# Attention projections of a two-stage decoder step: plain F32 on modulated activations, against three F32R terms on one shared, split activation

**Profiler page.** How to read it: one execution, slowest core, us unless ns; L and a number is a source line. 1 busy time by engine, 2 the same in 40 slices (tenths; PEclk the granted TensorE clock), 3 DMA queues, 4 the chain that set the end, 5 groups by cost and what they waited for, 6 DMA issues and landing times. The chain is left out here.

```text
span 1890.3 us, 33046 instructions
## 1 busy us (share of the span) xinstructions
PE 1668.3 (88%) x10523; PEld 1334.3 (71%) x10523; DVE 727.8 (39%) x1323; ACT 725.8 (38%) x1308; POOL 233.0 (12%) x375
## 2 busy tenths in 40 slices
PE   4599999999999959699898988989989799898698
PEld 3378989988988859566575665756666566665598
DVE  5517637537446443413215133151231512315421
ACT  2424243243243141344345343454434443445411
POOL 0010100100100000022030220301203112030000
PEclk7699989979989879899999999999999999999799
DMA  8532241231330253323121230222302213031143
GB/s 292 187 95 63 61 135 56 85 120 46 93 112 24 70 170 91 125 81 102 31 69 56 67 89 12 84 60 62 94 8 85 63 56 101 7 88 52 35 125 91
DMA packets 129198, 157.95 MB, mean 84 GB/s; under 512 B 13442, under 2 KB 104097, under 8 KB 129130
## 3 DMA queue, kind: packets, MB, share of 16 engines
q0 software_dynamic: 23776, 73.46, 13.2%
q1 hardware_dynamic: 94410, 70.54, 12.3%
q10 hardware_dynamic: 10944, 12.98, 2.0%
HBM read 127.33 MB, written 29.59 MB: 83 GB/s over the span
## 5 line engine op out<-in xcount | busy, mean ns | idle before, releaser
L1411 PE MATMUL at_psP<-B,w 128*128 128x352 f32 x768 | 239.4, 468 | 16.1 <-ACTq L1577 16.1
L1411 PEld LDWEIGHTS at_psP<-B,w 128*128 128x128 f32 x768 | 147.0, 194 | 98.5 <-issue 23.8
L1396 POOL DMA_DIRECT2D at_vc<-in_cache_v x256 | 137.9, 539 | 275.5 <-issue 275.5
L1122 PE MATMUL op_ps<-op_G_high,op_w_high 128*128 128x352 f32 x384 | 127.3, 331 | 30.1 <-DVE op_G_low L1192 25.6
L599 PE MATMUL gl_psP<-Hh,gl_w_high 128*128 128x352 f32 x384 | 131.9, 343 | 1.8 <-ACT gl_low L785 1.4
L1420 PE MATMUL at_psP<-w,B 128*128 128x128 f32 (+1 forms) x1152 | 132.4, 275 | 0.0
L1420 PEld LDWEIGHTS at_psP<-w,B 128*128 128x128 f32 (+1 forms) x1152 | 129.6, 183 | 2.7
L599 PE MATMUL gl_psP<-Hh,gl_w_low 128*128 128x352 f32 x384 | 128.1, 334 | 0.0
L599 PE MATMUL gl_psP<-Hl,gl_w_high 128*128 128x352 f32 x384 | 128.1, 334 | 0.0
L1122 PE MATMUL op_ps<-op_G_low,op_w_high 128*128 128x352 f32 x384 | 125.3, 326 | 0.0
L1122 PE MATMUL op_ps<-op_G_high,op_w_low 128*128 128x352 f32 x384 | 125.3, 326 | 0.0
(11 more groups left out here) (264 smaller groups left out, 3147.3 us busy)
## 6 DMA issues: line engine op xcount, KB each, us to landing
at_kc<-in_cache_k SPq DMA_DIRECT2D x256, 64.0 KB, 1.9
at_vc<-in_cache_v POOLq DMA_DIRECT2D x256, 64.0 KB, 2.2
w<-in_w_in_a POOLq DMA_DIRECT2D x24, 512.0 KB, 7.2
gl_wm<-in_ada_w_b POOLq DMA_DIRECT2D x24, 512.0 KB, 4.6
gl_wm<-in_ada_w_kv POOLq DMA_DIRECT2D x16, 512.0 KB, 6.4
su_w<-in_ada_w_a POOLq DMA_DIRECT2D x6, 1024.0 KB, 10.4
su_w<-in_ada_w_a SPq DMA_DIRECT2D x6, 1024.0 KB, 14.5
scr_xT<-B ACTq DMA_DIRECT2D x1, 4224.0 KB, 19.4
```

The lines of the kernel that those rows point to most:

```text
L1122: mm = nc.tensor.matmul(ps[:, u % 2, 0:THIRD], ws[:, b, k, :], thirds(gs[:, k, :])[j], start=(k == 0 and n == 0), stop=(k == KC - 1 and n ...
L1396: pool.dma_start(vc[:, bass.ds(n, 1), :], A["cache_v"][bass.ds(page, 1), :, bass.ds(i, 1), :].rearrange("n p h d -> p (n h) d")).then_inc( ...
L1411: mm = nc.tensor.matmul(psP[:, unit % 2, 0:THIRD], w[name][:, k, :], thirds(src[:, k, :])[unit % 3], start=(k == 0), stop=(k == KC - 1))
```

**Starting point.**

| | before |
|---|---|
| median of three runs | 1898.99 us (1894.92 to 1906.2) |
| profiled execution, its own time | 1891.95 us |
| span of the profile | 1890.3 us |
| granted TensorE clock, mean of the span | 0.93 of full speed |
| TensorE (matmul) busy | 1668.3 us, 88%, 10523 instructions |
| VectorE busy | 727.8 us, 39%, 1323 instructions |
| ScalarE busy | 725.8 us, 38%, 1308 instructions |
| `at_psP<-B,w` 352 columns (q, k) | x768, 239.4 us |
| `at_psP<-B,at_w_z` 352 columns (z) | x384, 114.9 us |
| `at_psP<-w,B` 128 columns (v) | x1152, 132.4 us |

**Computes.**

```python
def ada_mod(x, c, g, w_ada, b_ada, n):          # c is one vector for the prompt, one per sample
    parts = split(silu(c) @ w_ada + b_ada, n)   # shift, scale, ...
    return rms_norm(x, g) * (1.0 + parts[1]) + parts[0], parts[2:]

def shared_kv(x, c, ...):
    h, _ = ada_mod(x, c, g_kv, ...)
    k = rms_norm((h @ w_k).reshape(..., 8, 2, 64), g_k)
    v = (h @ w_v).reshape(..., 8, 128)

def diff_block(x, c, attend, lam, ...):
    h, (gate,) = ada_mod(x, c, norm_b, ...)
    q, z = split(h @ w_in, [1024])
    q = rms_norm(q.reshape(..., 8, 2, 64), g_q)
    o = rms_norm(attend(q, lam), g_sub) * (1.0 - lam_init)   # softmax(map 1) - lam * softmax(map 2), ALiBi, causal;
    return x + gate * ((o * silu(z)) @ w_out)                # samples also read 512 cached keys and values
```

**Modification.** The normed activation is no longer copied into two modulated ones. Its 1024 prompt columns are split once into a high and a low F32R part, Xh and Xl, in the place of B1 and B2. The prompt's scale is multiplied into each head's weights as they are split: ScalarE writes the high part, VectorE the low part. A projection of the prompt is then two halves of 512 columns, 24 F32R matmuls each (high by high, low weight by high, high weight by low). The 32 sample columns, modulated as before, and the prompt's shift as a 33rd are multiplied in plain F32 with the unsplit weights; the product of the shift is added as the bias of ScalarE's copy out of PSUM. v is now made like k, with channels on the partitions, and turned by nine transposes. The stage `normed` goes; its loads move into the output projection's block, its VectorE work into the attention block. The sample columns and the first half of the next head's k move ahead into the end of the head before. ScalarE loads one table that has both logarithm and exponential at three places. Buffers: z shares q's weight buffer, v shares k's, and the split k and v weights lie in one half of the score buffer S. VectorE's loop over the heads now goes through `over_heads` as the others' do.

The diff, cut to its core:

```diff
+            acc = K["B1"][:, KC - 1, :]
             sq = K["B1"][:, 2:4, :]
             rs = acc
             ps = c.enter_context(nc.psum_tensor("no_ps", [P, 4, 512], F32))
             norm = Norm(nc, K, K["B2"], rs, sq, acc, ps, [(K["B1"], M_B + 8, M_B), (K["B2"], M_KV + 8, M_KV)], 1)
-            out_proj(nc, A["w_out_a"], SCR["xT"], SCR["x1T"], K["B2"], M_A + 16, K, 0, norm, SCR["G"].rearrange("(k p) t -> p k t", p=P))
-            normed(nc, A, K, norm, tmp)
+            out_proj(nc, A["w_out_a"], SCR["xT"], SCR["x1T"], K["B2"], M_A + 16, K, 0, norm, SCR["G"].rearrange("(k p) t -> p k t", p=P),
+                     follow=((A["w_in_b"], "at_w_q_in"), (A["w_k"], "at_w_k_in")))
         attention(nc, A, OUT, K, norm)
         out_proj(nc, A["w_out_b"], SCR["x1T"], None, K["B1"], M_B + 16, K, 1, OUT=OUT)
...
+
+            @block.gpsimd
+            def _(pool):
+                for b, (then, name) in enumerate(follow):
+                    pool.wait_ge(s_lo, tile_split(KC - 2 + b))
...
-def normed(nc, A, K, norm, tmp):
...
-        w = {"q": K["w0"], "k": K["w1"], "z": tile("w_z", [P, KC, P])}
-        w["v"] = w["q"]
-        qT, kT, zs, rs = (tile(n, [P, T]) for n in ("qT", "kT", "zs", "rs"))
+        w = {"q": K["w0"], "z": K["w0"], "k": K["w1"], "v": K["w1"]}
+        qT, kT, zs = (tile(n, [P, T + 1]) for n in ("qT", "kT", "zs"))
...
-        th = wT[:, 0, 0:2 * THIRD].rearrange("p (a t) -> p a t", a=2)
+        split0 = tile("w_split", [P, 2, KC, P], F32R)
+        split1 = nc.alloc_sbuf_tensor_at("at_w_split1", [P, 2, KC, P], F32R, offset=S_at)
+        wh, wl = ({"q": x[:, n], "z": x[:, n], "k": y[:, n], "v": y[:, n]} for n, (x, y) in enumerate(((split0, split1),) * 2))
+        slot = lambda t: (t + 1) % 2
+        HALF = TP // 2
+        halves = lambda ap: [ap[:, HALF * j:HALF * (j + 1)] for j in range(2)]
+        th, ths = halves(wT[:, 0, :]), wT[:, 1, 0:TS]
...
-        hk, hb, G, ident, ones, vec = K["B2"], K["B1"], K["G"], K["ident"], K["ones"], K["vec"]
+        x, G, ident, ones, vec, mod = K["B2"], K["G"], K["ident"], K["ones"], K["vec"], K["mod"]
+        Xh, Xl = (nc.alloc_sbuf_tensor_at("at_x_" + n, [P, KC, T], F32R, offset=K[b + "_at"])[:, :, 0:TP] for n, b in (("high", "B1"), ("low", "B2")))
+        OF = {"k": (0, M_KV), "v": (0, M_KV), "q": (1, M_B), "z": (1, M_B)}
+        BEFORE = KC + 1 + 6 * HA + KC
...
-                def load_weights(name, i, used):
-                    pool.wait_ge(s_proj, i * UNITS + used)
+                def load_weights(name, i, used, split):
+
+                    pool.wait_ge(s_proj, used)
+                    pool.wait_ge(s_lo, split)
                     apart(pool, passed["pool"])
                     pool.dma_start(w[name][:], wd[name][:, :, bass.ds(i * P, P)]).then_inc(s_w[name], 16)
...
+                    load_weights("v", i, i * UNITS + (UNITS + 4), split_no("k", i))
+                    if not last:
...
                 pe.sem_inc(s_spv, 1)
-                def project(name, i, unit, src):
-
+                def project_samples(name, i, of, unit):
+
+                    pe.wait_ge(s_w[name], i * 16 + (16 * of + 16))
                     pe.wait_ge(s_pfree, i * UNITS + unit + 1)
                     for k in range(KC):
-                        mm = nc.tensor.matmul(psP[:, unit % 2, 0:THIRD], w[name][:, k, :], thirds(src[:, k, :])[unit % 3], start=(k == 0), stop=(k == KC - 1))
...
-                                                  start=(k == 0), stop=(k == KC - 1))
+                def project(name, i, of, unit, first=False):
+
+                    j = unit % 3 - 1
+                    pe.wait_ge(s_lo, split_no(name, i) + 4 * of)
+                    pe.wait_ge(s_pfree, i * UNITS + unit + 1)
+                    steps = [(k, n) for n in range(2) for k in range(KC)] + [(k, 2) for k in range(KC)]
+                    for r, (k, n) in enumerate(steps):
+                        if first and n == 2:
+                            pe.wait_ge(s_lo, BEFORE - KC + k + 1)
+                        mm = nc.tensor.matmul(psP[:, unit % 2, :], (wh, wl, wh)[n][name][:, k, :], halves((Xh, Xh, Xl)[n][:, k, :])[j],
+                                              start=(r == 0), stop=(r == 3 * KC - 1))
...
+
+                    def turn_v(r):
+                        lo, hi = GROUPS[r]
+                        pe.wait_ge(s_vt, 3 * i + (2, 3, 1)[r])
+                        if r:
+                            pe.wait_ge(s_v, 3 * i + r)
+                        for t in range(lo, hi):
+                            n = P if t < NT else TS
+                            part = vT[r][:, (t - lo) * P:(t - lo) * P + n] if t < NT else bv[:, 0:TS]
+                            mm = nc.tensor.transpose(psO[0:n, (t - lo) * P:(t - lo + 1) * P], part, ident[:])
+                        mm.then_inc(s_vops, 1)
...
-                    project("k", i, 3, hk)
-                    project("k", i, 4, hk)
+                    project("k", i, 0, 5)
+                    project_samples("z", i, 0, 6)
                     pe.wait_ge(s_ors, i + 1)
                     squares(0)
-                    project("k", i, 5, hk)
-                    pe.wait_ge(s_w["z"], 16 * (i + 1))
-                    for unit in range(6, 9):
-                        project("z", i, unit, hb)
+                    project("z", i, 0, 7)
+                    project("z", i, 0, 8)
                     pe.wait_ge(s_rs, 2 * i + 1)
                     squares(1)
-                    pe.wait_ge(s_w["v"], 16 * (i + 1))
-                    project_v(0, i)
+                    project_samples("v", i, 0, 9)
+                    project("v", i, 0, 10)
                     pe.wait_ge(s_qn, 2 * i + 2)
                     turn_k(0)
-                    project_v(1, i)
+                    scores(0)
+                    project("v", i, 0, 11)
                     turn_k(1)
-                    scores(0)
-                    project_v(2, i)
...
                     if not last:
-                        pe.wait_ge(s_w["q"], 16 * (i + 2))
-                        project("q", i, UNITS, hb)
+                        project_samples("q", i, 1, UNITS)
+                        pe.wait_ge(s_smin, 2 * SH * i + 2)
+                        project("q", i, 1, UNITS + 1)
...
@@ -1539,7 +1557,7 @@
                         mm = nc.tensor.matmul(psW[0:TS, at + NPG * SG * SL:at + (NPG + 1) * SG * SL], SS[:, h, PAST:PAST + TS], combr[:, h, :], start=True, stop=True)
                     mm.then_inc(s_wsps, 1)
                     if not last:
-                        project("q", i, UNITS + 1, hb)
...
                     if not last:
-                        project("q", i, UNITS + 2, hb)
+                        project_samples("k", i, 1, UNITS + 3)
...
                     pe.wait_ge(s_osq, i + 1)
                     pe.wait_ge(s_smin, 2 * SH * (i + 1))
                     for j in range(3):
                         mm = nc.tensor.matmul(psS[:, j, 0:THIRD], ones[:], thirds(sq)[j], start=True, stop=True)
                     mm.then_inc(s_oss, 1)
...
                     b = done(i, unit)
-                    A_(thirds(dst[:])[unit % 3], psP[:, b, 0:THIRD], ACT.Copy).then_inc(s_qk, 1)
+                    if unit % 3 == 0:
+                        A_(dst[:, TP:T + 1], psP[:, b, 0:TS + 1], ACT.Copy).then_inc(s_qk, 1)
+                    else:
+                        A_(halves(dst[:, 0:TP])[unit % 3 - 1], psP[:, b, :], ACT.Identity, bias=dst[:, T:T + 1]).then_inc(s_qk, 1)
                     act.wait_ge(s_qk, 6 * i + (unit if unit < 6 else unit - UNITS + 6) + 1)
...
+                def high(name, i, of=0):
+
+                    act.wait_ge(s_w[name], i * 16 + (16 * of + 16))
+                    for k in range(KC):
+                        last = A_(wh[name][:, k, :], w[name][:, k, :], ACT.Copy, scale=mod[:, OF[name][1] + 8 + k, 0:1])
+                    last.then_inc(s_hi, 1)
+
...
+
...
+                            A_(th[unit - 7], psP[:, b, :], ACT.Tanh, scale=0.5, bias=zs[:, T:T + 1]).then_inc(s_pfree, 1)
+
+                    def value_out(unit):
+
+                        b = done(i, unit)
+                        if unit == 9:
+                            A_(bv[:], psP[:, b, 0:TS + 1], ACT.Copy).then_inc(s_vt, 1)
+                        else:
+                            A_(vT[unit - 10], psP[:, b, :], ACT.Identity, bias=bv[:, TS:TS + 1]).then_inc(s_vt, 1)
+                        act.wait_ge(s_vt, 3 * i + (unit - 9) + 1)
...
-                        A_(v[0:n, lo:hi, :].rearrange("p a d -> p (a d)"), psP[0:n, b, 0:(hi - lo) * P], ACT.Copy).then_inc(s_v, 1)
-                        act.wait_ge(s_v, 3 * i + r + 1)
-                        act.sem_inc(s_pfree, 1)
                         act.wait_ge(s_kops, 3 * i + r + 1)
                         A_(ko[0:n, lo:hi, :].rearrange("p a d -> p (a d)"), psW[0:n, 0:(hi - lo) * P], ACT.Copy).then_inc(s_ko, 1)
...
+                        act.wait_ge(s_vops, 3 * i + r + 1)
```

(150 more changed lines are left out.)

76 lines of the change are left out of this document (48 added, 28 removed).

**Outcome.** Change in run time: -3.2%.

The kernel takes 1839.44 us (median of four runs, 1835.14 to 1841.56), against 1896.95 us for the kernel before in its four runs (1894.73 to 1906.2). The ratio is 0.9683, 95% interval 0.9655 to 0.971: 57.5 us less. The profiled executions differ by 50.4 us only: the one of before, 1891.95 us, was among the fastest of its kernel, and the one of after, 1841.56 us, was the slowest of its four. What follows compares their spans, 1890.3 and 1839.9 us.

What follows compares the result with a forecast made beforehand. TensorE was taken to bound the attention stage: eight heads at 7.5 us gain 60 us, the start loses 10 us less some 2 us, so 52 us less, 1847 us, shaded to 1850 us, range 1825 to 1878 us.

Steps and rivals of the forecast that it cites:

- TensorE's time was the limit: Attention stage: TensorE's work stands back to back through the projections, with gaps only in the softmax part and at head seams.
- An F32R matmul on 512 columns takes 0.23 us: Prompt projections: in proportion from 0.16 us on 352 columns, 512 need about 0.23 us, so 48 matmuls need 11.0 us.
- The 33 columns cost 1.8 us per projection: Plain F32 part of each projection: 16 records set by their weight loads, about 0.12 us each, 1.8 us.
- A head gains 7.5 us, in all 60 us: Attention heads: 4.5 us for q, k and z, 0.8 us for v, 2.2 us for the filled wait; eight heads.
- The wait ahead of the sums over G: End of a head: TensorE's wait of 2.16 us there is filled by half a key projection.
- v gives back 1.5 us in a chain of copies: Value projection: of 3.6 us saved, nine transposes give back 1.3 us and the chain of 0.6 us copies about 1.5 us.
- 10 us are lost at the start, less 2 us: Attention stage start: subtractions and the first weight split lose 10 us, less some 2 us for a stage boundary and table load.
- Fewer table loads help little: ScalarE: fewer table loads help little; the only size given is within some 2 us for a stage boundary and a table load.
- the sum of the prediction: Whole kernel: 60 us gained over eight heads and the loss at the start sum to 52 us less, 1847 us.
- waits on splits: TensorE waiting for split weights: the forecast was shaded from 1847 us to 1850 us for these.

**Why the prediction was right, and where a step was off.**

The forecast was 1850 us, 1825 to 1878; measured were 1839.4 us. The main cause is the arithmetic of the prompt's projections: with them as plain F32 matmuls and all else as changed, the kernel took 1927.2 us, 88 us more, and was slower than before (ratio 1.0134). A projection is two halves of 512 columns, 64 halves in all; three terms of eight F32R matmuls take 5.51 us a half and eight plain F32 ones 6.87 us. The Trainium skill, page "FP8 and Floating Point Precision", section "TensorE Precision Notes", counts four passes through the array for true F32. If each of the three terms is one pass, a half would be three quarters of 6.87 us by that page, an estimate of 5.15 us. The trace has 5.51 us, so the order is as that count has it and the gain smaller.

Point by point:

- **TensorE's time was the limit.** It held. With seven of the eight matmuls on the 33 columns left out (48 us of TensorE) the kernel got 37.5 us shorter, and with plain F32 in the halves (87 us more) 88 us longer. The 70.0 us of splits on VectorE and ScalarE's splits beside them made TensorE wait once, 7.6 us at the start of the attention stage.
- **An F32R matmul on 512 columns takes 0.23 us, in proportion from 352 columns at 0.16 us.** Measured: 0.230 us.
- **The 33 columns cost 1.8 us per projection.** Measured 1.70 us. With seven of their eight matmuls left out the kernel took 1801.9 us, 37.5 us less than the changed one, where their own time is 48 us; 9.2 us of waits for the cached keys and 2.9 us for VectorE appeared.
- **A head gains 7.5 us, in all 60 us.** The number held. From seam to seam, a seam being the passage from one head to the next, seven heads gained 52.8 us (7.5 us each), the first one 8.5 us (12.2 us late at its first large matmul, 3.7 us late at its end), 61.2 us together. Its parts were not all as forecast: the wait in the next point stands at seven seams between eight heads and was counted eight times, 2.2 us too much, and the forecast has neither the shorter waits nor the slower clock of the softmax part (below).
- **The wait ahead of the sums over G (for the norm of the head's output), 2.16 us per head, is filled by half a key projection.** It was, but the forecast priced only the wait itself. With that key half put back behind the sums the kernel took 1871.0 us, 31.6 us more; 25.3 us of them lie in the seven stretches that hold a seam. A wait of 1.87 us returned at each of seven seams, and after it the granted clock stood at 0.52 and 0.62 for two windows of 2 us, so the work that follows cost another 1.9 us. The kernel before has the same fall at three of its seven seams: at 1299.41 us its sums over G took 3.38 us until the next matmul instead of 1.87 us, with the clock at 0.50.
- **v gives back 1.5 us in a chain of copies** (v is now made with channels on the partitions and turned by nine transposes, which ScalarE copies out). Measured 2.28 us of waits against 0.70 us before, 1.6 us more. Two things came behind the chain that the forecast doesn't have: the granted clock stood at 0.51 to 0.59 over the next 7 us in all eight heads (before in one head, and at 1.00 in six), and TensorE's two largest groups of waits for the softmax part's results fell from 56.5 to 43.3 us. Together they left that part no longer than before: from the scores behind the chain to the next q projection it took 41.1 to 42.8 us in seven heads, and 40.7 to 43.5 us before. That the chain brings the slow clock is not shown, since no run left the chain out.
- **10 us are lost at the start, less 2 us.** Measured from the start of the normalizing, 10.6 us are lost, and the stage boundary with its table load saves 1.6 us: 9.0 us against 8. The first large matmul comes 12.2 us later all the same, because the output projection ahead of it ended 3.1 us later, and this term the forecast doesn't have. Most of it comes from the table shared by logarithm and exponential: without its three loads that projection ended 2.8 us earlier (next point). The trace names the eight subtractions (9.17 us) and the split of the first weights behind them on VectorE as what TensorE waited for; an order of VectorE that serves TensorE earlier wasn't tried.
- **Fewer table loads help little.** In sum they don't help at all: without the three loads of the one table that has both logarithm and exponential, 43 others came back, 55 us of ScalarE, and the kernel took 1839.95 us, 0.5 us more, which is less than its runs differ. That is a balance, and the forecast had only its one side. Fewer loads gained 1.7 us ahead of the attention stage and 2.5 us ahead of the first block; but in that block a common load stands ahead of copies that TensorE waits for, this wait grew from 3.8 to 9.5 us, and the block took 575.6 instead of 568.2 us. The Trainium skill, page "ScalarE: Activation LUTs", section "Rules for kernel authors", advises the set that has both functions; the trace agrees that it saves loads (16 instead of 48 in the attention stage, 1.28 us each), and TensorE's waits for ScalarE in that stage are the same with and without the common loads (8.6 us for v's copies in either, for one): there they stood off the path.

The spans add up: 61.2 us gained over the eight heads, 12.2 us lost ahead of them, and 1.3 us gained after the last make the 50.4 us between the two profiled spans, but for rounding; the sum of the prediction was 52 us. That the two lie so near is in part luck: the shorter waits of the softmax part, the slower clock behind the chain that turns v and the longer first block stand in no term of the forecast, and they nearly cancel. The forecast lay 11 us high; 3 us of that were put on for waits on splits that came only at the start. The rest is the distance between its 52 us and the medians: from the 1898.99 us that it started from to 1839.44 us are 59.6 us. The kernel before varies from 1891.6 to 1907.95 us from run to run, and that part wasn't traced to a cause.

**What to carry to other kernels.**

Compare number formats by the distance between starts in the timeline, not by the length of a record or the busy time of a group: here records of 0.33 us started 0.16 us apart. Folding a modulation into weights moves work to engines that wait anyway, but a narrow block of columns that stays apart in plain F32 is dear: 33 columns cost 1.70 us where 512 in F32R cost 5.51 us. A record of plain F32 starts every 0.11 us here whether it has 16, 33 or 128 columns. A short wait of TensorE between two dense stretches can cost twice its length (3.8 us for a wait of 1.87 us), so work that can be moved into it is worth more than the wait says. A lower mean clock is no loss by itself: look whether the stretch in which it fell got longer. Count table loads by where they stand and not by their sum: 32 of them came and went in the attention stage at no cost, while one per head ahead of copies that TensorE waits for cost it 5.7 us of waits in the first block's four heads.

**What was not expected of the hardware.**

With the key half put back behind the sums over G, an idle time of 1.87 us between matmuls was followed at all seven seams by a granted clock of about half for some 3 us. An idle time of 2.16 us at the same place in the kernel before was followed by full clock at four of seven seams (sums over G of 1.87 us) and by a slow stretch at the other three (2.50, 3.20 and 3.38 us until the next matmul). Which of the two happens wasn't settled. The transfers don't decide it: their share stood at 0.82 in the window of a slow seam (1300 to 1302 us) and at 0.89 in that of one at full clock (1540 to 1542 us). In the kernel before, the one full head without a slow stretch took 118.1 us, and the five with one to three took 119.4 to 121.0 us. That this makes the runs of one kernel differ is likely, but not shown.

The clock fell without any wait, too. In one head of the kernel after, behind 2.2 us of matmuls on 16 columns, the first 16 matmuls of a q half took 5.37 us (1489.57 to 1494.94 us) instead of the 3.79 us of the next head, and TensorE's windows show why:

```profile
1488.00:1490.00 2.00, 2.00 (x17) 1.00 0.00 0
1490.00:1492.00 2.00, 2.00 (x8) 0.65 0.03 10
1492.00:1494.00 2.00, 2.00 (x6) 0.50 0.19 55
1494.00:1496.00 2.00, 2.00 (x10) 1.00 0.12 34
```

In the other six heads of the kernel after that have such a half, and in the kernel before (at 1522.63 us), the same thin matmuls were followed by full clock. Over the attention stage the mean granted clock was 0.97 before and 0.94 after. Most of the difference is the slow stretch behind the turning of v, and the softmax part in which it lies took no longer than before; whether it would have been shorter at full clock, no run shows.
